# First norm applied to the products in one stage with the loading, a late wait for the last gate store, and keys and first tiles of U loaded in the query projection

## The chip, the cores and the metric

The kernel runs on one NeuronCore of a Trainium2 chip. Five engines work beside each other: TensorE (PE, with its weight loads as PEld), VectorE (DVE), ScalarE (ACT), GpSimd (POOL) and SyncE (SP), which here issues nearly all plain transfers. The metric is device time in microseconds (us) of one execution, lower is better; the time before is the median of three timed runs.

## The reference

One layer of a hybrid decoder serves a prompt of 512 tokens and 8 sequences of 8 sampled tokens together, T = 576 tokens of D_MODEL = 1024 values. Only these lines matter here:

```python
def rmsnorm(x, g):
    y = xf * lax.rsqrt(jnp.mean(xf * xf, -1, keepdims=True) + RMS_EPS)
    return (y * g).astype(x.dtype)

h = rmsnorm(x, lp['attn_norm'])
z = h @ lp['w_in']                  # columns of RWKV, of NSA, and of the merge gates
...                                 # RWKV-7 mixing and NSA attention from z, merged, x = x + merged @ w_out
# peer_ffn(rmsnorm(x, lp['ffn_norm']), lp), for each token:
q = (hb @ lp['peer_wq']).reshape(PEER_BLOCK, PEER_HEADS, 2, PEER_DK // 2)
s = jnp.einsum('thcd,hcnd->thcn', q, lp['peer_keys'])
...                                 # top 16 of each half, top 16 of their sums: 16 experts e of 16384 for each head
act = jax.nn.gelu(jnp.einsum('td,thkd->thk', hb, lp['peer_u'][e]))
out = jnp.einsum('thk,thkd->td', gate * act, lp['peer_v'][e])
```

The factor rsqrt(mean) belongs to a token, so it can be applied to x before a projection or to the products after it.

## The kernel before

Activations are kept transposed: 128 partitions hold 128 channels, KD = 8 such column parts make up the 1024 channels, and the 576 tokens lie along the free dimension, worked on in two halves of TH = 288. A weight tile is 128 output channels by 1024 inputs (512 KB) and stands in a ring of 4 (`WeightRing`). Products are made nearly in full precision from halves: each operand is split into a rounded `hi` and a rest `lo`, and `three_passes` multiplies hi x hi, hi x lo and lo x hi. So one weight tile takes 8 parts x 3 passes x 2 halves = 48 matmuls.

The program is a row of stages. Each stage is a Block with one instruction list for each engine, and a stage begins on every engine only when all have ended the one before. Inside a stage the order on an engine is the order of the code, and semaphores (`wait_ge`, `then_inc`) tie the engines together.

- `load_stage` loads x (8 parts) and small tables, ScalarE squares each part (L173), PE sums the squares over the channels with a matrix of ones into PSUM banks 0 and 1 (L178), and VectorE and ScalarE make rs = 1 / sqrt(mean) (L189, L184, L192).
- `project_stage` follows for z: VectorE scales a part of x by gain and rs (`normed`, L289), ScalarE rounds it to `h_hi` (L294), VectorE takes the rest `h_lo` (L298). PE takes the first two weight tiles part by part beside a small gate product (L395, L403), then tiles 2 to 23 one after the other. VectorE rounds and splits the weights (L346, L348), ScalarE copies each finished tile to z (L451). VectorE also makes the token shift `xs` in the last seven tiles (L356 to L359). At the end five transposes and two sigmoids turn the gate rows (L434, L454, L456). The same function serves two later projections, the query projection (`peer_wq`, 8 tiles, into q) among them.
- `search_stage` takes q against the keys (`scores`, L2245) and at the same time multiplies all 128 tiles of U by the last 320 tokens (`up_tile`, L2233), whose products go to DRAM as `dots`. U tiles stand in a ring of three (`UTiles`), with rounding on ScalarE (L2294) and the split on VectorE (L2390). SyncE loads the keys, two index tables and the first three U tiles at the head of the stage (L2200 to L2202, L2125). Later the stage builds a matrix of gates for the first 256 tokens and stores it in eight pieces of 2 MB (L2218), alternately from a buffer g and from the memory of q. At its end SyncE waits for all stores (L2222).
- `experts_stage` runs over the 128 tiles of U and V for the first 256 tokens (L2657, L2669), with the gate matrix loaded back (L2594) and used by VectorE (L2785), while GpSimd gathers single rows for the other 320 tokens (L2631, L2635), which PE mixes (L2685).
- `finish_stage` makes the last norm and the embedding gate.

## Time and profile before

| | us |
|---|---|
| median of 3 runs (2783.57 to 2787.4) | 2784.13 |
| the profiled execution | 2798.72 |
| its span, first to last instruction | 2796.9 |
| PE busy in it | 2546.8 (91%) |
| VectorE busy | 1495.4 (53%) |
| ScalarE busy | 1053.0 (38%) |
| GpSimd busy | 813.7 (29%) |

The stages around the change stand in the span so: loading from 0 to about 21.7, first projection to 196.9, query projection from 1159.0 to about 1222.1, search to about 1784.9, experts to about 2705. The mean granted clock of TensorE is 0.939 of full speed. A busy share is a mean over stages with different limits; what a seam between stages is worth is read from the timeline around it. The profiled execution is 14.6 us longer than the median of the timed runs.

### The profile page before, as it was taken

What the parts mean: (1) busy time and instruction counts of PE and PEld (TensorE: products, weight loads), DVE (VectorE), ACT (ScalarE), POOL (GpSimd) and SP (SyncE); (2) the same over time, 40 slices, a digit from 0 to 9 for tenths busy, and PEclk for the clock granted to TensorE, in tenths of its full rate; (3) what the DMA queues carried; (4) which work ended last, traced back from release to release, by engine and by line L of the source; (5) the groups of instructions that cost most, each with busy time, mean ns of one, the idle gap of its engine ahead of it and who ended that gap; (6) DMA issues with size and microseconds to landing.
All of it is one profiled execution on the core that took longest, in us unless ns stands there. A gap on an engine that the chain in (4) does not pass through costs nothing. (4 is left out here: it accounts for less than half of the span.)

```text
span 2796.9 us, 52287 instructions
## 1 busy us (share of the span) xinstructions
PE 2546.8 (91%) x20574; PEld 2154.5 (77%) x20574; DVE 1495.4 (53%) x3931; ACT 1053.0 (38%) x1851; POOL 813.7 (29%) x782
## 2 busy tenths in 40 slices
PE   7986887898965998799999989799999999999999
PEld 6985874786544987799999989677777777777768
DVE  3356444313754323448999976455555555555544
ACT  2123111213632120224444468544444444444442
POOL 0000000000000000001110188577767776777720
PEclk8997996897885999999999999899999999999999
DMA  3210000622202212135566646899999999999951
GB/s 116 83 43 22 4 5 17 191 86 65 74 14 83 76 53 68 61 98 183 184 188 185 191 151 219 299 369 373 353 358 346 361 364 358 346 355 356 364 207 44
DMA packets 208077, 511.28 MB, mean 183 GB/s; under 512 B 31970, under 2 KB 100322, under 8 KB 206370
## 3 DMA queue, kind: packets, MB, share of 16 engines
q1 hardware_dynamic: 151522, 340.04, 35.9%
q0 software_dynamic: 56320, 167.98, 16.0%
q8 instruction: 164, 2.69, 0.4%
q14 instruction: 71, 0.58, 0.1%
HBM read 463.49 MB, written 48.56 MB: 183 GB/s over the span
## 5 line engine op out<-in xcount | busy, mean ns | idle before, releaser
L2368 POOL TENSOR_TENSOR wide<-wide,sif 128x2048 f32<-128x2048 f32 (+1 forms) x10 | 52.7, 5268 | 1564.1 <-DVE wide L2484 1564.1
L2631 POOL DMA_INDIRECT dots<-dots,place x320 | 318.8, 996 | 182.1 <-issue 84.8
L2635 POOL DMA_INDIRECT v_row<-in_peer_v,expert x320 | 320.7, 1002 | 97.5 <-issue 97.5
L2233 PE MATMUL ps<-h_hi,u_hi 128*128 128x320 f32 x1024 | 321.4, 314 | 11.1 <-DVE u_lo L2390 11.1
L2233 PE MATMUL ps<-h_lo,u_hi 128*128 128x320 f32 x1024 | 317.7, 310 | 0.0
L2233 PE MATMUL ps<-h_hi,u_lo 128*128 128x320 f32 x1024 | 317.6, 310 | 0.0
L2657 PE MATMUL ps<-h_hi,u_hi 128*128 128x256 f32 x1024 | 298.6, 292 | 11.3 <-DVE u_lo L2766 11.3
L2657 PE MATMUL ps<-h_lo,u_hi 128*128 128x256 f32 x1024 | 290.7, 284 | 0.0
L2657 PE MATMUL ps<-h_hi,u_lo 128*128 128x256 f32 x1024 | 290.3, 283 | 0.0
L2774 DVE TENSOR_TENSOR v_lo<-v_raw,v_hi 128x256 fp32r<-128x256 f32 x512 | 183.5, 421 | 174.2 <-ACT v_hi L2715 174.2
L2657 PEld LDWEIGHTS ps<-h_hi,u_hi 128*128 128x128 f32 x1024 | 195.8, 191 | 84.8 <-issue 68.2
L2766 DVE TENSOR_TENSOR u_lo<-u_raw,u_hi 128x256 fp32r<-128x256 f32 x512 | 183.3, 422 | 117.4 <-ACT u_hi L2708 117.4
L2390 DVE TENSOR_TENSOR u_lo<-u_raw,u_hi 128x1024 fp32r<-128x1024 f32 x128 | 180.1, 1409 | 86.7 <-ACT u_hi L2294 86.3
L2669 PE MATMUL ps<-v_hi,w_hi 128*128 128x512 f32 x512 | 211.1, 412 | 1.5 <-DVE w_lo L2790 1.5
L2233 PEld LDWEIGHTS ps<-h_hi,u_hi 128*128 128x128 f32 x1024 | 193.2, 189 | 14.4 <-DVE u_lo L2390 13.8
L2669 PE MATMUL ps<-v_lo,w_hi 128*128 128x512 f32 x512 | 201.7, 394 | 0.0
L2657 PEld LDWEIGHTS ps<-h_lo,u_hi 128*128 128x128 f32 x1024 | 196.5, 192 | 5.2
L2669 PE MATMUL ps<-v_hi,w_lo 128*128 128x512 f32 x512 | 200.2, 391 | 0.0
L2657 PEld LDWEIGHTS ps<-h_hi,u_lo 128*128 128x128 f32 x1024 | 196.3, 192 | 0.0
L395 PE MATMUL ps<-h_hi,w_hi 128*128 128x288 f32 x768 | 169.0, 302 | 27.2 <-DVE w_lo L348 27.2
L2233 PEld LDWEIGHTS ps<-h_lo,u_hi 128*128 128x128 f32 x1024 | 193.3, 189 | 0.0
L2233 PEld LDWEIGHTS ps<-h_hi,u_lo 128*128 128x128 f32 x1024 | 193.1, 189 | 0.0
(497 smaller groups left out, 5319.3 us busy)
## 6 DMA issues: line engine op xcount, KB each, us to landing
u_raw<-in_peer_u SPq DMA_DIRECT2D x256, 512.0 KB, 7.1
v_raw<-in_peer_v SPq DMA_DIRECT2D x128, 512.0 KB
dots<-dots SPq DMA_DIRECT2D x128, 160.0 KB, 1.8
g<-gate_matrix SPq DMA_DIRECT2D x32, 512.0 KB, 9.1
wt<-in_w_in SPq DMA_DIRECT2D x24, 512.0 KB, 3.6
pages<-in_cmp_pages SPq DMA_DIRECT2D x64, 128.0 KB, 2.0
kv_pages<-in_sel_pages SPq DMA_DIRECT2D x64, 128.0 KB, 2.0
wt<-in_w_zg SPq DMA_DIRECT2D x16, 512.0 KB, 3.5
```

Of the source, the lines that this page charges most:

```text
L395: mm = nc.tensor.matmul(k.bank(2 * (n % ring) + h, TH), lhs, r[:, c, h * TH:(h + 1) * TH], start=c == 0 and m == 0, stop=c == KD - 1 and m ...
L2233: mm = nc.tensor.matmul(k.bank(j % 2, TX), lhs, r[:, c, TD:T], start=c == 0 and p == 0, stop=c == KD - 1 and p == 2)
L2368: nc.gpsimd.tensor_tensor(hot4, hot4, which, ALU.mult).then_inc(numbered, 1)
L2390: nc.vector.tensor_tensor(u_lo[:, j % RH], u_raw[:, j % RU], u_hi[:, j % RH].bitcast(F32), ALU.subtract).then_inc(parted, 1)
L2631: nc.gpsimd.indirect_dma_start(dots[:, s:s + 1], None, dots_flat, bass.IndirectOffsetOnAxis(f.place[:, s:s + 1], 0)).then_inc(d_got[s % SL ...
L2635: nc.gpsimd.indirect_dma_start(v_row(s), None, v_rows, bass.IndirectOffsetOnAxis(f.expert[:, s:s + 1], 0)).then_inc(v_got[s % SLOTS], 16)
L2657: mm = nc.tensor.matmul(up_bank(j), lhs, r[:, c, 0:TD], start=c == 0 and n == 0, stop=c == KD - 1 and n == 2)
L2669: mm = nc.tensor.matmul(k.bank(g), lhs, r, start=j == 0 and n == 0, stop=j == NT - 1 and n == 2)
L2766: last = nc.vector.tensor_tensor(u_lo[:, j % 2, part], u_raw[:, (NT + j) % RU, part], u_hi[:, j % 2, part].bitcast(F32), ALU.subtract)
L2774: last = nc.vector.tensor_tensor(v_lo[:, j % 2, part], v_raw[:, j % RV, part], v_hi[:, j % 2, part].bitcast(F32), ALU.subtract)
```

## The change

`load_stage` is gone. A new function `first_stage` loads x and makes the first projection. ScalarE rounds x times the gain to `h_hi`, VectorE takes the rest, and PE multiplies these without rs; the squares are summed beside the products in banks 4 and 5 (`SquareSums` gets a ring of 2). When a tile is finished, VectorE multiplies it by rs on the way from PSUM to z (`take`), and the gate rows are scaled likewise. ScalarE does all rounding of weights, and three rounded weight tiles are kept instead of two. `project_stage` loses the gates and the shift, and gets `coming`: SyncE loads the keys, the index tables and the first three U tiles behind the last weight tile of the query projection. The search ends without a wait for the last gate store from q's memory; SyncE waits for it in `experts_stage` after the first two V loads, ahead of the first gate loads, and ScalarE before it first writes `rows`. `rows` and an unused tile are placed so that what is written early lies elsewhere than the memory being stored.

```diff
+def first_stage(k, weights, rhs, dst, gates, shift):
...
+        @block.sync
+        def _(sp):
...
+            sp.dma_start(k.params[:], k.d["params"]).then_inc(params_in, 16)
+            load_x(0)
+            weights.load(sp, 0, 0)
+            sp.dma_start(gates[1].rearrange("p c n -> p (c n)"), gates[0]).then_inc(gate_w, 16)
+            load_x(1)
+            sp.dma_start(k.ones[:], k.d["ones"]).then_inc(ones_in, 16)
+            weights.load(sp, 1, 1)
+            for c in range(2, KD):
+                load_x(c)
+                if c in (4, 6):
+                    weights.load(sp, c // 2, c // 2)
...
+        @block.scalar
+        def _(act):
+            def high(n):
+                act.wait_ge(arrived[n % ring], 16 * (n // ring + 1))
+                if n >= RW:
+
+                    act.wait_ge(multiplied, n - RW + 1)
+                nc.scalar.activation(w_hi[:, n % RW], wt[:, n % ring], ACT.Copy).then_inc(rounded, 1)
...
+            for c in range(KD):
+                act.wait_ge(x_in[c], 16)
+                nc.scalar.activation(h_hi[:, c, :], k.x[:, c, :], ACT.Copy, scale=k.par("attn_norm", c)).then_inc(h_rounded, 1)
+                if c < 2:
+                    high(c)
+                sums.square(act, c)
+                if c == 5:
+                    high(2)
+            sums.root(act)
+            act.wait_ge(gate_mm, 1)
+            nc.scalar.activation(halves(g_rows[:]), k.ps[0:NGATE, 6:8, 0:TH], ACT.Copy).then_inc(gate_rows, 1)
+            for n in range(RW, ntiles):
+                high(n)
...
+        @block.vector
+        def _(dve):
...
+            def take(n):
+
+                dve.wait_ge(multiplied, n + 1)
+                nc.vector.tensor_tensor(halves(dst[:, n, :]), k.pair(2 * (n % ring)), halves(k.rs[:]), ALU.mult).then_inc(
+                    taken, 1)
...
+            sums.invert(dve, ch)
+            dve.wait_ge(gate_rows, 1)
+            nc.vector.tensor_tensor(g_rows[:], g_rows[:], k.rs[0:NGATE, :], ALU.mult).then_inc(gate_scaled, 1)
+            dve.wait_ge(prev_in, 16)
+            todo = [(12, 13)] + [(n, n + 1) for n in range(0, 12, 2)]
+            for n in range(RW, ntiles):
+                low(n)
+                take(n - RW)
+                if n - RW >= RCOLS and todo:
+                    last = shift_two(todo.pop(0))
...
+        @block.tensor
+        def _(pe):
...
+            for c in range(KD):
+                pe.wait_ge(h_lowered, c + 1)
+                if c == 0:
+                    pe.wait_ge(gate_parted, 1)
+                gate(c)
+                if c == 0:
+                    pe.wait_ge(ones_in, 16)
+                sums.sum(pe, c)
+                for n in range(2):
+                    if c == 0:
+                        pe.wait_ge(parted, n + 1)
+                    tile(n, c)
+            for n in range(2, ntiles):
+                pe.wait_ge(parted, n + 1)
+                if n == 2:
+
+                    pe.wait_ge(sums.mean, 1)
+                if n == 3:
+
+                    pe.wait_ge(gate_rows, 1)
+                if n >= ring:
+
+                    pe.wait_ge(taken, n - ring + 1)
...
 def project_stage
...
+            if coming is not None:
+                us, c = coming
+                sp.dma_start(c.keys.rearrange("p h n -> p (h n)"), k.d["keys"]).then_inc(c.loaded, 16)
+                sp.dma_start(c.iota[:], k.d["iota16"]).then_inc(c.loaded, 16)
+                sp.dma_start(c.slots[:], k.d["iota128"]).then_inc(c.loaded, 16)
+                for j in range(us.SIZE):
+                    us.load(sp, j)
...
 def search_stage
...
-            for e in range(2):
-                sp.wait_ge(g_stored[e], 16 * (TD // TB // 2))
+
+            sp.wait_ge(g_stored[0], 16 * (TD // TB // 2))
+            sp.wait_ge(g_stored[1], 16 * (TD // TB // 2 - 1))
...
 def experts_stage
...
             for j in range(RV):
                 load_v(j)
+
+            sp.wait_ge(g_stored[1], 16 * (TD // TB // 2))
             for i in range(RG):
                 load_g(i)
```

PE at the start of the program, before: the sums of squares (`sq,ones`) stand in a stage of their own, then the gate product (`g_hi`, `g_lo`) and the first tile's three passes.

```order
L178 MATMUL ps<-sq,ones 128x288 x16
L199 UNCONDITIONAL_BRANCH
L390 UNCONDITIONAL_BRANCH
L403 MATMUL ps<-h_hi,g_hi 24x288 x2
L403 MATMUL ps<-h_lo,g_hi 24x288 x2
L403 MATMUL ps<-h_hi,g_lo 24x288 x2
L395 MATMUL ps<-h_hi,w_hi 128x288 x2
L395 MATMUL ps<-h_lo,w_hi 128x288 x2
L395 MATMUL ps<-h_hi,w_lo 128x288 x2
```

PE at the start, after the change:

```order
L491 UNCONDITIONAL_BRANCH
L504 MATMUL ps<-h_hi,g_hi 24x288 x2
L504 MATMUL ps<-h_lo,g_hi 24x288 x2
L504 MATMUL ps<-h_hi,g_lo 24x288 x2
L176 MATMUL ps<-sq,ones 128x288 x2
L496 MATMUL ps<-h_hi,w_hi 128x288 x2
L496 MATMUL ps<-h_lo,w_hi 128x288 x2
L496 MATMUL ps<-h_hi,w_lo 128x288 x2
```

The 16 matmuls of the sums have moved into the eight columns, two behind each column's gate product, and two stage boundaries at the start have become one.

SyncE from the query projection (`peer_wq`) into the search, before; `u_raw` are the U tiles, `dots` the first store of a product:

```order
L245 DMA wt<-in_peer_wq 128x1024 x8
L309 UNCONDITIONAL_BRANCH
L2198 UNCONDITIONAL_BRANCH
L2200 DMA keys<-in_keys 128x1024
L2201 DMA iota<-in_iota 128x16
L2202 DMA slots<-in_iota 128x128
L2125 DMA u_raw<-in_peer_u 128x1024 x4
L2212 DMA dots<-dots 128x320
```

SyncE at the same place after the change:

```order
L204 DMA wt<-in_peer_wq 128x1024 x8
L286 DMA keys<-in_keys 128x1024
L287 DMA iota<-in_iota 128x16
L288 DMA slots<-in_iota 128x128
L2212 DMA u_raw<-in_peer_u 128x1024 x3
L268 UNCONDITIONAL_BRANCH
L2282 UNCONDITIONAL_BRANCH
L2212 DMA u_raw<-in_peer_u 128x1024
L2291 DMA dots<-dots 128x320
```

Six loads have moved ahead of the stage boundary, behind the eight weight loads; the fourth U load stays where it was.

SyncE from the search into the experts, before; `gate_matrix<-q` is the last gate store:

```order
L2218 DMA gate_matrix<-q 128x4096
L2163 UNCONDITIONAL_BRANCH
L2588 UNCONDITIONAL_BRANCH
L2591 DMA v_raw<-in_peer_v 128x1024 x2
L2594 DMA g<-gate_matrix 128x8x128 x2
```

SyncE at the same place after the change, with the semaphores that each row waits for:

```order
L2297 DMA gate_matrix<-q 128x4096 [waits h_rounded_26]
L2250 UNCONDITIONAL_BRANCH [waits g_stored0_155,x_in7_27,g_stored1_155,stored1_188,stored0_188]
L2669 UNCONDITIONAL_BRANCH [waits barrier_Pool_Activation_PE_DVE_SP_release]
L2672 DMA v_raw<-in_peer_v 128x1024 x2
L2675 DMA g<-gate_matrix 128x8x128 [waits g_stored1_155]
L2675 DMA g<-gate_matrix 128x8x128
```

The instructions stand as before, but the first gate load carries the wait for the last store; the wait at the search's end is for one store fewer.

## Rows read from the trace of the kernel before

**Rows 1.** Experts' window: its us, busy PE, PEld, DVE, ACT, POOL, PEclk, DMA, GB/s.

```profile
1885.00:1985.00 100.00, 100.00 (x653) 73.56 (x650) 52.56 (x153) 48.44 (x82) 71.71 (x72) 1.00 0.99 366
```

**Rows 2.** Windows: the first projection's start and its steady part.

```profile
21.65:37.50 15.85, 9.02 (x36) 7.60 (x37) 12.74 (x18) 6.68 (x9) 0.00 (x0) 0.50 0.62 208
53.00:200.00 147.00, 141.43 (x1061) 141.16 (x1061) 65.03 (x101) 19.06 (x30) 0.00 (x0) 0.99 0.21 70
```

**Rows 3.** Timeline, loading and first projection: start, us, engine, line, operation [idle before <-releaser].

```profile
4.66 2.21 ACT L173 ACTIVATE sq<-x 128x576 f32<-128x576 f32 x3 [2.67 <-DMA x<-in_x]
...
17.41 3.75 DVE L192 RECIPROCAL rs<-rs 128x576 f32<-128x576 f32 x1 [0.75 <-ACT rs L184]
...
26.39 0.65 PE L403 MATMUL ps<-h_hi,g_hi 128*24 128x288 f32 x2 [10.52 <-DVE g_lo L370]
...
33.19 0.68 PE L403 MATMUL ps<-h_hi,g_hi 128*24 128x288 f32 x2
...
37.51 0.47 PE L403 MATMUL ps<-h_hi,g_hi 128*24 128x288 f32 x2
...
53.32 0.53 PE L395 MATMUL ps<-h_hi,w_hi 128*128 128x288 f32 x2 [1.37 <-DVE w_lo L348]
...
194.40 0.65 ACT L451 ACTIVATE z<-ps 128x576 f32<-128x576 f32 x1 [5.75 <-PE ps L395]
195.07 1.28 ACT L454 ACT_TABLE_LOAD   x1
```

**Rows 4.** Timeline around the start of the search.

```profile
1159.00 25.69 SPq L245 DMA_DIRECT2D wt<-in_peer_wq  x8
...
1222.12 0.33 SPq L2200 DMA_DIRECT2D keys<-in_keys  x1
...
1231.05 0.64 PE L2233 MATMUL ps<-h_hi,u_hi 128*128 128x320 f32 x1 [0.86 <-DVE u_lo L2390]
...
1236.96 0.44 ACT L2301 ACTIVATE dots<-ps 128x320 f32<-128x320 f32 x1 [3.23 <-PE ps L2233]
...
1240.48 0.44 ACT L2301 ACTIVATE dots<-ps 128x320 f32<-128x320 f32 x1 [2.14 <-PE ps L2233]
...
1293.17 2.06 PE L2245 MATMUL ps<-keys,q 64*128 64x128 f32 x32
...
1307.86 0.42 PE L2233 MATMUL ps<-h_hi,u_hi 128*128 128x320 f32 x1 [1.79 <-DVE u_lo L2390]
```

**Rows 5.** Line 2222, SyncE's last waits of the search: ns, first and last start.

```profile
L2222 SPq EVENT_SEMAPHORE  x2: 28/28/28, 1778.6 to 1784.5; - x2
```

**Rows 6.** Timeline at the start of the experts.

```profile
1784.96 2.00 ACT L2708 ACTIVATE u_hi<-u_raw 128x1024 fp32r<-128x1024 f32 x2 [6.78 <-PEq L2163]
...
1787.53 0.58 PE L2657 MATMUL ps<-h_hi,u_hi 128*128 128x256 f32 x1 [11.27 <-DVE u_lo L2766]
...
1794.83 0.43 DVE L2785 TENSOR_TENSOR w<-act,g 128x256 f32<-128x256 f32 x1 [2.38 <-DMA g<-gate_matrix]
...
1796.98 0.50 PE L2669 MATMUL ps<-v_hi,w_hi 128*128 128x512 f32 x1 [1.47 <-DVE w_lo L2790]
...
1804.22 1.04 PE L2685 MATMUL ps<-v_row,dots 128*1 128x512 f32 x8 [2.75 <-DVE dots L2796]
```

**Rows 7.** Windows: one microsecond of the loading.

```profile
3.00:4.00 1.00, 0.00 (x0) 0.00 (x0) 0.00 (x0) 0.00 (x0) 0.00 (x0) 1.00 1.00 362
```

**Rows 8.** Line 2998, a product of 576 columns from PSUM and rs on VectorE.

```profile
L2998 DVE TENSOR_TENSOR sig<-ps,rs x7: 751/758/758, 2737.1 to 2784.6; 128x576 f32<-128x576 f32 x7
```

**Rows 9.** The chain that ended last: one sum of squares in the last stage.

```profile
2729.04 0.97 PE ps L178 x4
```

**Rows 10.** Line 2218, the eight gate stores: from issue to landing.

```profile
DMA to landing us min/median/max: 6.2/7.4/8.3
```

**Rows 11.** Windows: behind PE's stop of 2.75 us.

```profile
1804.22:1816.00 11.78, 11.78 (x71) 8.07 (x72) 6.54 (x21) 5.13 (x9) 9.11 (x9) 0.86 0.91 322
```

**Rows 12.** Waits of VectorE in the search: who, for whom, us in total, times, longest.

```profile
DVE u_lo L2390 <- ACT u_hi L2294: 86.3, 52, 19.3
```

More of the change, by code:

```diff
@@ L299, in rest, with project_stage @@
                                        ALU.subtract).then_inc(self.lowered, 1)
-def project_stage(k, weights, ntiles, gain, rhs, dst, gates=None, shift=None):
+def project_stage(k, weights, ntiles, gain, rhs, dst, coming=None):
     nc = k.nc
@@ L312, in project_stage @@
         norm = NormTiles(k, ctx, gain, rhs)
[L313 to L320 removed]
+        rounded, parted, multiplied, taken = k.sems(ctx, "rounded", "parted", "multiplied", "taken")
         block = ctx.enter_context(nc.Block())
@@ L378, in _ @@
                 norm.rest(dve, c)
-            todo = [] if shift is None else [(12, 13)] + [(n, n + 1) for n in range(0, 12, 2)]
-            if todo:
-                dve.wait_ge(prev_in, 16)
             for n in range(2, ntiles):
                 split(n)
-                if todo and n >= RCOLS + 2:
-                    last = shift_two(todo.pop(0))
-            assert not todo
-            if shift is not None:
-                ch.link(last)
         @block.tensor
@@ L398, in tile @@
                     mm.then_inc(multiplied, 1)
-            def gate(c):
-                for n, (lhs, r) in enumerate(three_passes(g_hi[:, c, :], g_lo[:, c, :], r_hi, r_lo)):
-                    for h in range(2):
-                        mm = nc.tensor.matmul(k.ps[0:NGATE, 6 + h, 0:TH], lhs, r[:, c, h * TH:(h + 1) * TH],
-                                              start=c == 0 and n == 0, stop=c == KD - 1 and n == 2)
-                if c == KD - 1:
-                    mm.then_inc(gate_mm, 1)
             for c in range(KD):
                 pe.wait_ge(norm.lowered, c + 1)
-                if gates is not None:
-                    if c == 0:
-                        pe.wait_ge(gate_parted, 1)
-                    gate(c)
                 for n in range(2):
@@ L419, in _ @@
                 pe.wait_ge(parted, n + 1)
-                if n == 3 and gates is not None:
-                    pe.wait_ge(gate_rows, 1)
                 if n >= ring:
@@ L427, in _ @@
                     tile(n, c)
-            if gates is not None:
-                pe.wait_ge(taken, ntiles - ring + 1)
-                for tt in range(5):
-                    n = min(P, T - tt * P)
-                    mm = nc.tensor.transpose(k.ps[0:n, 0, tt * NGATE:(tt + 1) * NGATE], g_rows[:, tt * P:tt * P + n],
-                                             k.ident[0:NGATE, 0:NGATE])
-                mm.then_inc(gate_turned, 1)
         @block.scalar
@@ L445, in _ @@
                 norm.round(act, c)
-            if gates is not None:
-                act.wait_ge(gate_mm, 1)
-                nc.scalar.activation(halves(g_rows[:]), k.ps[0:NGATE, 6:8, 0:TH], ACT.Copy).then_inc(gate_rows, 1)
             for n in range(ntiles):
@@ L2199, in _ @@
         def _(sp):
-            sp.dma_start(keys.rearrange("p h n -> p (h n)"), k.d["keys"]).then_inc(loaded, 16)
-            sp.dma_start(iota[:], k.d["iota16"]).then_inc(loaded, 16)
-            sp.dma_start(slots[:], k.d["iota128"]).then_inc(loaded, 16)
-            for j in range(RU):
-                us.load(sp, j)
             for j in range(max(NT, last_step + 1)):
@@ L2733, in take_rows @@
                     act.wait_ge(summed, 2 * b + half + 1)
+                    if b == 0 and half == 0:
+                        act.wait_ge(g_stored[1], 16 * (TD // TB // 2))
                     if b >= 2 and half == 0:
```

201 lines of the change are left out of this document (115 added, 86 removed).

## The prediction

> **What bounds the kernel now.** I read three views, in this order. First the windows: in the long stretches TensorE has no time to give. Where the experts run, PE is busy for 100.00 of 100 us at granted clock 1.00, with the DMA engines at 0.99 [rows 1]; in the first projection it stands at clock 0.99 while VectorE is busy for 65.03 of 147 us [rows 2]. A change that adds no matmul passes can therefore only win at the seams where PE stands still or runs slowly. The timeline of all engines shows such seams, and the change touches three. At the program's start PE has its first product at 26.39, after 10.52 us of idling, and until 37.50 it runs at clock 0.50, the lower of its two levels (1.2 and not 2.4 GHz) [rows 2, 3]. At the search's start its first tile of U comes at 1231.05, although the stage began at 1222.12 [rows 4]. At the experts' start it begins at 1787.53, and SyncE's waits at the search's end show why: the store of dots is in at 1778.6, the last gate store only at 1784.5 [rows 5, 6]. Last I read who waits for whom, for what becomes late when a seam closes.
>
> **Part 1: first stage.** Before, the norm stands ahead of all products: the squares' sum, the root, a reciprocal of 3.75 and a stage boundary, and only then the first weight tile is fetched. Now the products take x times the gain, the weights come with x, and the factor is applied when a tile leaves PSUM. The working of the new start:
> - First product. The first part of x was in at 4.66 behind one small table [rows 3]; it again has one ahead of it. Behind it come the first weight tile and the gate weights, 0.62 MB, at the 362 GB/s of that time [rows 7] 1.7 us; the gate weights' two splitting passes of 192 columns take less than 1.0 by the 0.76 of a pass over 576 [rows 8], and I take 1.0. PE starts at 7.4. At the 208 GB/s of the later burst [rows 2] it would be 8.7.
> - One column (a gate product, a sum of squares, two tiles) is 18 pairs of halves. At the low level they took 37.51 - 33.19 = 4.32 [rows 3]; at the high one, 22 tiles of 48 matmuls took 194.40 - 53.32 = 141.1, so 6.41 a tile, 0.134 a matmul, and 18 take 2.40. The sum of squares, formerly a stage of its own, adds 0.97 at the high level [rows 9] and, as twice that, 1.94 at the low one. I take the first column wholly low, 6.3, and seven high, 7 x 3.37 = 23.6.
> - So tile 2 starts at 7.4 + 6.3 + 23.6 = 37.3 and not at 53.32: **16.0 us less**. Whether later parts of x arrive in time: all of x and four weight tiles are 4.7 MB, at 208 GB/s in by about 26, and the last column begins at 33.9.
>
> What is late next: tile 2 needs banks 4 and 5, where the squares were summed; they are read within 0.76 (the same pass, from PSUM) while the last column's two tiles, 1.6, still run. Tile 3 needs VectorE to have done the mean, the gate rows' scaling (not shown; 0 to 0.76, I take 0.76) and its split (0.76 x 1024/576 = 1.35), round ScalarE's root (0.76) and the reciprocal (3.75 [rows 3]): 7.4 in all, begun 1.6 before tile 2, so done 5.8 into its 6.41. If that slips by a microsecond it costs the excess, once. From then on the 22 tiles cost 6.41 as before: VectorE gives 22 roundings to ScalarE and gets 24 takes of 0.76.
>
> At the stage's end ScalarE no longer copies z (195.07 - 194.40 = 0.67) nor loads a table after it (1.28) ahead of the gates' sigmoids [rows 3]; the load has room while the last tiles run. Between 0.67 and 1.95; the five transposes before the sigmoids and VectorE's last take remain, so I take **1.5**.
>
> **Part 2: keys and U in the query projection.** SyncE issues the three tables and three tiles of U behind the last weight load, whose issue ended at 1184.7 [rows 4], so they are in long before 1222. Six issues move past nothing else; the weight loads are all ahead of them. The scores then start at 1222.2 and take 2.06 at the high clock [rows 4]. The first U tile needs rounding and a split, for which the experts' start shows 1787.53 - 1784.96 = 2.57 [rows 6]: PE begins it at 1224.7. It takes 3.52 (1240.48 - 1236.96), so its copy comes at 1228.2 and not at 1236.96: **8.7 us less**. Of this 2.4 is clock: before, that tile took 5.91 because PE had stood still. Now PE stands for about 1 us between the stages; after a stop of 1.47 the following 24 matmuls took 4.49 and stayed high [rows 6]. If the clock falls after all, scores and first tile take twice as long and 3.1 is left of the 8.7. For later steps the order is as before: a U load waits for the copy of a product and moves with PE.
>
> **Part 3: the late wait for the last gate store.** SyncE leaves the search at 1778.6 and not 1784.5 [rows 5], so rounding, splitting, the V loads and GpSimd's gathers start 5.9 earlier. New is the wait ahead of the gate loads; behind it on SyncE stand those loads and the next loads of U and V, none of which anyone needs in the next microseconds except the first gate load, which VectorE already waited for before (2.38, until 1794.83) [rows 6].
> - Two U tiles, before 1787.53 to 1795.51, now end at 1789.6.
> - The last store took 6.3 to land with little beside it; the eight of its kind took 6.2 to 8.3 [rows 10], and now V loads and gathers run beside it. I take 6.9, at 1785.1. The gate load followed the boundary by 9.9 before; the V loads ahead of it are now in the queue early, so I give it 8.3: VectorE goes on at 1793.4 and PE 2.15 later, at 1795.55.
> - PE has then stood for 5.95 us. After a stop of only 2.75 it ran the next 11.78 us at 0.86 [rows 6, 11], a loss of 1.65. So its next 24 matmuls take not 4.49 but about 6.7, to 1802.2.
> - The gathered dots, which PE waited for until 1804.22, come 5.9 earlier, at 1798.3: no wait there. That leaves 2.0, and the 1.65 of slow clock behind the former stop is not paid again: **3.6 us less**. The bounds: 5.9 if the gate load comes with the rest; a loss of 1 if the store takes 8.3 and the load after it gets 3 slower too.
>
> With 8.3 for the store and 9.3 for the load after it, 1.2 of the 3.6 is left. The Trainium skill ("DMA: Bandwidth & Descriptors", Queues, rings and completion order) says that each DMA engine takes turns between the queues that have work, packet by packet. By that rule the gathers, which now overlap the store's second half, take a share from it, and the total would be 27.4 and not 29.8; no row of before shows a gather beside this store.
>
> **Sum.** 16.0 + 1.5 + 8.7 + 3.6 = 29.8 us. The profiled execution took 2798.72 with a span of 2796.9, so 2768.9 in its terms; the median of the three timed runs is 14.6 lower, and I take the sum from it: 2784.13 - 29.8 = 2754.3. All that lies between is bounded by PE, so it moves along.
>
> **Rivals.**
> - *The clock stays low longer.* Two more columns at the low level cost 2 x 2.9, and the search's start pays its 5.6 again: 18.4 less, 2765.7. For it: between 26.39 and 37.50 PE worked 11 us at 0.50 [rows 2, 3]. Against it: there it stopped twice for operands; now each column's operands come well ahead.
> - *The search's lead is lost to VectorE.* PE waited 1.79 for VectorE's split at 1307.86 [rows 4]; if VectorE can't follow, the 2.4 of clock are waited away there: 27.4 less, 2756.7. Against it: VectorE itself waited 86.3 - 19.3 = 67 us for rounded tiles in this stage [rows 12], so it can catch up.
> - *The gate loads come no earlier* (the store at 8.3): also 2756.7.
> - *The change does not do what it says at the search*: the U tiles land, but the stage starts no earlier because another engine arrives late at the boundary: 21.1 less, 2763.0. Nothing in the rows names such an engine.
> - *Slower.* Freeing the banks passes from a nearly idle ScalarE to VectorE, where it stands behind a split that waits for ScalarE's rounding. If PE had to stand for this chain at each of the 22 tiles, 1.35 a tile would eat the gain and from 1.6 on the kernel is slower: 2 us a tile gives 2784.1 - 29.8 + 44 = 2798. It needs a chain of 8.0 us per tile; VectorE's mean was 65.03 / 147 x 6.41 = 2.8 [rows 2], the take adds 0.76 in place of a cast, and the split runs two tiles ahead.
>
> **How the numbers follow.** My case has 0.58; clock 0.16; VectorE in the search 0.10; gate loads 0.10; no earlier start 0.03; slower 0.02; no change 0.01. The first, third and fourth lie between 2750 and 2760. Upwards the range takes in the low clock, 2766. Downwards the bounds are a first column that turns high midway (1.5 more), 0.4 at the stage's end and 2.3 at the experts: 2750, and I set 2749. A measurement of this kernel can tell 0.2%, 5.6 us, from no change; all cases but the last two pass that: faster 0.97, same 0.01, slower 0.02.
>
> **What would show it.** In the new profile: PE's first product at 7 to 9, tile 2 at about 37 and no PE wait in the 22 tiles after it; the gap between the query projection and the scores near 1 us, and the copy of the first U product about 6 us after the stage begins; SyncE's V loads right behind the last gate store, VectorE waiting for the gate load longer than 2.38, no PE wait at the first gathered rows. Wrong would be: a column above 4 us after the first, PE waiting for takes, a first U tile at the low clock, or experts that begin 6 us earlier and end no earlier.

## The result, and the profile after

The changed kernel took 2768.23 us (median of four runs, 2767.38 to 2771.63) against 2785.77 before (four runs, 2783.57 to 2794.07): ratio 0.9934, 95% interval 0.9911 to 0.9957. A second set gave 2767.88 against 2790.16, ratio 0.9913 (0.9894 to 0.9932). So it is faster, by 17.5 and 22.3 us in these two sets, but not by the 29.8 us of the forecast: 2768.2 lies above 2754.3 and above the end of the range, 2766.

The profiled executions say something else: spans of 2796.9 before and 2769.5 after, so 27.4 less. The experiments below are mostly about these two numbers, 27.4 in a pair of traces and some 20 in timed runs.

The windows of the changed kernel that answer to [rows 2]: us, busy PE, PEld, DVE, ACT, POOL, granted clock, DMA share, GB/s, for the first column, the seven others, and 36.80 to 159.70.

```profile
8.15:13.41 5.26, 5.26 (x22) 4.25 (x23) 4.08 (x5) 4.20 (x6) 0.00 (x0) 1.00 1.03 406
13.41:36.80 23.39, 23.39 (x156) 20.69 (x154) 5.67 (x7) 8.91 (x12) 0.00 (x0) 1.00 0.35 123
36.80:159.70 122.90, 122.90 (x924) 122.90 (x923) 62.75 (x90) 22.65 (x23) 0.00 (x0) 1.00 0.23 74
```

PE does not stand still once it has begun: busy time equals the window in all three. The seven columns take 3.34 each at clock 1.00, so the two more at the low level that the first rival had are not there. The timeline of the same stage, against [rows 3]: start, us, engine, line, operation, idle time before it and what ended it.

```profile
8.15 0.64 PE L504 MATMUL ps<-h_hi,g_hi 128*24 128x288 f32 x2 [8.15 <-DVE g_lo L471]
8.60 0.68 PE L504 MATMUL ps<-h_lo,g_hi 128*24 128x288 f32 x2
...
13.41 0.43 PE L504 MATMUL ps<-h_hi,g_hi 128*24 128x288 f32 x2
13.68 0.42 PE L504 MATMUL ps<-h_lo,g_hi 128*24 128x288 f32 x2
...
36.80 0.43 PE L496 MATMUL ps<-h_hi,w_hi 128*128 128x288 f32 x2
...
36.94 3.75 DVE L190 RECIPROCAL rs<-rs 128x576 f32<-128x576 f32 x1 [0.75 <-ACT rs L182]
...
41.40 1.21 DVE L441 TENSOR_TENSOR w_lo<-wt,w_hi 128x1024 fp32r<-128x1024 f32 x1
...
159.74 1.28 ACT L432 ACT_TABLE_LOAD   x1
...
178.19 0.25 ACT L432 ACTIVATE gates<-ps 128x96 f32<-128x96 f32 x1 [17.16 <-PE ps L541]
```

PE starts at 8.15 and not at 26.39, tile 2 at 36.80 and not at 53.32. The reciprocal of 3.75 stands where it did not stand before, beside tile 2, and the split behind it is done at 42.6, before PE needs it. The table load is 18 us ahead of the sigmoid that wants it.

The search's start, against [rows 4], and PE's first wait for VectorE in it:

```profile
1202.40 0.65 ACT L352 ACTIVATE q<-ps 128x576 f32<-128x576 f32 x1 [5.70 <-PE ps L323]
...
1203.36 2.06 PE L2325 MATMUL ps<-keys,q 64*128 64x128 f32 x32 [0.99 <-PEq L268]
...
1205.77 0.41 PE L2313 MATMUL ps<-h_hi,u_hi 128*128 128x320 f32 x1 [0.36 <-DVE u_lo L2470]
...
1209.60 0.44 ACT L2381 ACTIVATE dots<-ps 128x320 f32<-128x320 f32 x1 [1.32 <-PE ps L2313]
...
1280.54 0.41 PE L2313 MATMUL ps<-h_hi,u_hi 128*128 128x320 f32 x1 [1.76 <-DVE u_lo L2470]
```

PE stands for 0.99 and 0.36 us between two stages, its scores take 2.06, and the copy of the first product follows the last copy of q by 7.20 us. The wait for VectorE is as long as before (1.79, now 1.76).

The start of the experts, against [rows 6]:

```profile
1752.59 0.32 SPq L2297 DMA_DIRECT2D gate_matrix<-q  x1
1753.52 1.62 SPq L2672 DMA_DIRECT2D v_raw<-in_peer_v  x2
...
1754.28 1.16 POOL L2714 DMA_INDIRECT dots<-dots,place  x1 [17.20 <-POOLq L2250]
...
1756.12 0.58 PE L2740 MATMUL ps<-h_hi,u_hi 128*128 128x256 f32 x1 [5.47 <-DVE u_lo L2852]
...
1761.65 1.02 SPq L2675 DMA_DIRECT2D g<-gate_matrix  x2
...
1771.35 0.43 DVE L2871 TENSOR_TENSOR w<-act,g 128x256 f32<-128x256 f32 x1 [5.79 <-DMA g<-gate_matrix]
...
1773.51 0.80 PE L2752 MATMUL ps<-v_hi,w_hi 128*128 128x512 f32 x1 [9.74 <-DVE w_lo L2876]
```

V loads and gathers do start behind the store, and PE begins 5.47 us after its last work and not 11.27. But the last store, which had landed after 6.2 (the least of the eight in [rows 10]), now lets the gate load go only after 9.06; VectorE has its gates 9.70 after that, and PE, which had stood for 1.47 at this place, stands for 9.74.

### The profile page after: what moved, and what is told of

Same layout as the page of the kernel before. It is cut to its first block and busy times, and to the rows that moved or that the text cites. A ratio compares the mean times of both kernels' runs of the same rounds, so it can differ in the third digit from the quotient of the medians.

```text
span 2769.5 us, 52269 instructions
## 1 busy us (share of the span) xinstructions
PE 2535.2 (92%) x20574; PEld 2145.6 (77%) x20574; DVE 1491.3 (54%) x3926; ACT 1061.0 (38%) x1849; POOL 810.9 (29%) x782
## 5 line engine op out<-in xcount | busy, mean ns | idle before, releaser
L2740 PEld LDWEIGHTS ps<-h_hi,u_hi 128*128 128x128 f32 x1024 | 195.1, 190 | 79.0 <-issue 68.2
L2313 PEld LDWEIGHTS ps<-h_hi,u_hi 128*128 128x128 f32 x1024 | 192.7, 188 | 14.5 <-DVE u_lo L2470 13.9
L2740 PEld LDWEIGHTS ps<-h_hi,u_lo 128*128 128x128 f32 x1024 | 195.6, 191 | 0.0
L2798 ACT ACTIVATE v_hi<-v_raw 128x1024 fp32r<-128x1024 f32 x128 | 135.6, 1059 | 131.5 <-PE ps L2752 124.0
```

Source lines behind the costliest of these rows:

```text
L2313: mm = nc.tensor.matmul(k.bank(j % 2, TX), lhs, r[:, c, TD:T], start=c == 0 and p == 0, stop=c == KD - 1 and p == 2)
L2740: mm = nc.tensor.matmul(up_bank(j), lhs, r[:, c, 0:TD], start=c == 0 and n == 0, stop=c == KD - 1 and n == 2)
L2798: nc.scalar.activation(v_hi[:, j % 2], v_raw[:, j % RV], ACT.Copy).then_inc(v_rounded, 1)
```

## The experiments

**What one trace is worth.** The first four ran on one chip: the kernel before once more, and each part of the change alone. The later runs are on three other chips, each with runs of the kernel before beside them; its medians on the four chips are 2787.70 to 2790.16.

`same`: no edit.

> The kernel before, unchanged. Its first profiled execution took 2798.72 us, 14.6 more than the median of its timed runs, while the changed kernel's profiled execution took 2771.63, within 4 us of its other runs; traced against traced the change saves 27.4 us, timed against timed 17.5. Theory 'one long execution': the profiled execution of before was long at a seam that the change removes (the start and the first projection, the start of the search, the start of the experts), because everywhere else both traces have equal steps; a second profile then has a span near 2782 and is shorter by some 14 at one or two of these seams. Rival 'the profile always adds': the second profile takes 2797 again. Rival 'the stretches between': the second profile is shorter in stretches that the change leaves alone (197 to 1159, the experts' 130 tiles). Timed, all expect 2784 to 2788 and a ratio of 1.000.

Median 2789.73 in 12 runs, ratio 1.0006 (0.999 to 1.0022); the trace has a span of 2781.1, not 2797. It is not shorter at one seam: set against the first trace it gains 1.2 us by 50, 10 by 460 and 16 by the search's start, in steps, 12.3 of the 15.8 between the first projection's end and the last product of the query projection. So neither the first theory nor "the profile always adds" holds; the third did, for most of it. Runs of this kernel simply lie far apart: 73 runs of it, timed beside the experiments on four chips, go from 2776.76 to 2799.55, median 2788.74; 34 of them on one chip from 2780.34 to 2797.22. In 57 runs (45 of these and the 12 of this copy) the time follows the time at the low clock, worked out from each run's span and mean granted clock: 0.37 us per us, correlation 0.84. The three runs given at first, 2784.13, were a low sample, and the profiled execution, 2798.72, an extreme one.

`first`: the first stage alone; keys and U loaded in the search, which waits for the last store.

```diff
-  project_stage(k, ring, KD, "ffn_norm", h, q, coming=(us, consts))
+  project_stage(k, ring, KD, "ffn_norm", h, q)
...
-  sp.wait_ge(g_stored[1], 16 * (TD // TB // 2 - 1))
+  sp.wait_ge(g_stored[1], 16 * (TD // TB // 2))
```

> Part 1 alone: the first stage of the changed kernel, the keys and tiles of U loaded at the head of the search, the search waiting for the last gate store. In the traces this part is worth 18.1 us up to the end of the first projection. If it is worth that in timed runs, 2786 - 18 = 2768, and nothing is left for parts 2 and 3. Theory 'one long execution' with the excess at the start: 18.1 - 10 to 14, so 2778 to 2782. With the excess shared in proportion over the three parts (17.5 / 27.4): 11.6 less, 2774.

2775.82 (11 runs), ratio 0.9949 (0.9934 to 0.9964): 14.2 us less by the ratio, 13.1 by the medians, with an uncertainty of 4.

`search`: load stage and first projection as before, the six loads in the query projection, the search's wait as before.

> Part 2 alone: loading stage and first projection as before, the keys, index tables and first three U tiles loaded behind the last weight of the query projection, the search waiting for the last gate store. In the traces the first product of U came 8.6 us earlier, and 1.6 of it were lost where PE waits for VectorE's split. If that holds in timed runs, 7.0 less: 2779. In proportion to the timed gain 4.5 less: 2781.5. If the excess stood here: under 2 less, 2784 or more. The forecast had 8.7 less: 2777.

2782.88 (12 runs), ratio 0.9982 (0.9967 to 0.9997): 5.0 less, with an uncertainty of 4.

`late`: only the wait for the last store as in the change.

> Part 3 alone: the wait for the last gate store moved behind the first two V loads of the experts, all else as before. In the traces the experts came out 0.9 us ahead, because the last store took 9.0 us and not 6.9 and the gate load after it 9.7. If that holds in timed runs: 0.9 less, 2785, which can't be told from no change. The forecast had 3.6 less: 2782. If the excess stood at this seam (the profiled execution of before had an unusually long start of the experts), slower than before: 2786 to 2792.

2785.73 (12 runs), ratio 0.9996 (0.9981 to 1.0011): not to be told from no change; the ratio makes it 1.1. The three together, each from its ratio and the 2788.87 of that set, are 20.3. That is the gain that was measured for the whole; it is the traced sum that is too large for timed runs.

**More runs of the change, and its third part.** `again` is the changed kernel.

> The changed kernel once more. The kernel before had a median of 2784.1 in its first three runs but of 2788.9 in 34 later ones that lie between 2780 and 2797; stage by stage, the traces of four executions with the old and two with the new form of each part give 16.3 us for part 1 (first stage's end at 195.2 on average, now 178.9), 7.5 for part 2 (last q copy to last dots copy 553.2, now 545.7) and 1.1 for part 3 (last dots copy to the experts' 17th product 134.06, now 132.95): 24.9. Theory 'scatter': both kernels scatter by some 5 us from run to run through stretches at the low clock in the middle stages, four runs of the changed kernel were too few, and its centre is 2788.9 - 24.9 = 2764; ratio 0.991. Rival 'a floor': its runs keep to 2767 to 2771 as before, median 2768, and a part of the traces' saving is given back elsewhere; ratio 0.9925.

2767.88 in six runs; with the first four, 2762.74 to 2771.63 and a median of 2768.2. The median is the rival's. The ratio, 0.9913, is the theory's, because the kernel before ran slower in this set (2790.16); its interval holds both. Against the median of the 73 runs the ten are 20.5 less, with an uncertainty of 2, so 4 of the traced 24.9 us are missing. The ten keep to 9 us, where 11 runs of the kernel before on the same chip spread over 16.

`gath_late`: the gathers wait for the store.

```diff
+  pool.wait_ge(g_stored[1], 16 * (TD // TB // 2))
   for s in range(SLOTS):
       fetch_dots(s)
```

> The changed kernel, but GpSimd waits for the last gate store before its first gather. In the changed kernel the store took 9.0 us with gathers and two V loads beside it, the gate load behind it 9.7, and PE stood for 9.74. Theory 'the gathers take from the store': it lands in about 7.0, the gate load takes 8 to 9, PE's stop is 6 to 7.5; the rows are gathered 8 us later, so PE may wait for the first ones instead, by up to 3. Rival 'the V loads': the store stays at 9.0 and PE's stop at 9 to 10.

One run, 2771.34. Its SyncE, VectorE and PE rows at the same place:

```profile
1748.01 0.32 SPq L2297 DMA_DIRECT2D gate_matrix<-q  x1
1748.94 1.62 SPq L2672 DMA_DIRECT2D v_raw<-in_peer_v  x2
1756.95 1.01 SPq L2675 DMA_DIRECT2D g<-gate_matrix  x2
...
1761.19 0.43 DVE L2872 TENSOR_TENSOR w<-act,g 128x256 f32<-128x256 f32 x1 [0.62 <-DMA g<-gate_matrix]
...
1763.61 0.80 PE L2753 MATMUL ps<-v_hi,w_hi 128*128 128x512 f32 x1 [3.93 <-DVE w_lo L2877]
...
1774.22 1.88 PE L2769 MATMUL ps<-v_row,dots 128*1 128x512 f32 x8 [4.78 <-DVE dots L2883]
```

From store to gate load it is 8.94 without a single gather beside it: gathers are not needed to slow the store. The load is faster: from its issue to VectorE 4.24 us and not 9.70, where the first gather starts only 0.27 us behind it and not 7.4 us ahead of it. PE then waits 4.78 for the rows instead, and from the last dots copy to the experts' 17th product it takes 137.3 us, not 133. The rival had the store's time; neither had PE's stop, 3.93.

`v_late`: V loads behind the first gate load.

```diff
-  for j in range(RV): load_v(j)
   sp.wait_ge(g_stored[1], 16 * (TD // TB // 2))
-  for i in range(RG): load_g(i)
+  load_g(0)
+  for j in range(RV): load_v(j)
+  load_g(1)
```

> The changed kernel, but the two V loads of the experts' start are issued behind the first gate load and not ahead of the wait for the last gate store. Theory 'the gathers take from the store': the store takes 8.5 to 9 as before, the gate load follows at once and VectorE gets its gates as early or 1 us earlier, but V comes 10 us later and PE waits for the split of V: its stop is 10 to 14. Rival 'the V loads': the store lands in 7.0, PE's stop is still 9 to 12 since V is now late.

One run, 2766.88. The store landed after 8.5, with gathers and without V loads, and PE waited for V:

```profile
1744.88 0.32 SPq L2297 DMA_DIRECT2D gate_matrix<-q  x1
1753.43 0.38 SPq L2675 DMA_DIRECT2D g<-gate_matrix  x1
...
1768.37 0.79 PE L2751 MATMUL ps<-v_hi,w_hi 128*128 128x512 f32 x1 [12.34 <-DVE w_lo L2875]
```

Its gate load, with gathers beside it and V loads behind it, landed 7.5 after its issue. So V loads alone (8.9), gathers alone (8.5) or both (9.0) cost the store 2 to 3 us, each alone from one trace; with neither it took 6.2 or 6.3 in each trace of the old order. (Both cost 9.0 in four traces of the full kernel, 7.4 in one where the middle was left out.)

`split`: of the last store, the columns of the first eight tiles go first; the first two gate loads wait for these alone.

```diff
+  sp.dma_start(k.g_dram[s][:, 0:AHEAD * TB], flat[:, 0:AHEAD * TB]).then_inc(g_ahead, 16)   # search, AHEAD = 8
...
+  load_v(0)                                             # experts
+  sp.wait_ge(g_ahead, 16)
+  sp.wait_ge(g_stored[1], 16 * (TD // TB // 2 - 1))
+  load_g(0)
+  load_v(1)
+  load_g(1)
+  sp.dma_start(k.g_dram[TD // TB - 1][:, AHEAD * TB:], last_g[:, AHEAD * TB:N_KEYS * TB]).then_inc(g_stored[1], 16)
```

> The changed kernel, but the last gate store is cut in two: the columns of the first eight expert tiles (128 KB) go first, the first two gate loads wait for these alone, and the other 1.9 MB are stored behind them, waited for ahead of the third gate load. Theory 'PE waits for the store's landing': the first piece lands in 2.5 to 3.5 us, the gate load comes some 5 us earlier than now, PE's stop of 9.74 shrinks to 2 to 5, and from the last dots copy to the experts' 17th product it takes 126.5 to 129 and not 132.95; timed 4 to 6 us under the changed kernel. Rival 'the bytes are the limit': store, gate loads, V, U and gathers all have to move, so the wait moves to V, U or the gathered rows and the 132.95 stay within 1.

2763.29 (six runs), ratio 0.9901 (0.988 to 0.9922), whose interval holds the 0.9913 of the changed kernel. The piece landed after 1.7, and PE no longer waits for gates:

```profile
1746.60 0.58 PE L2750 MATMUL ps<-h_hi,u_hi 128*128 128x256 f32 x1 [5.47 <-DVE u_lo L2862]
1755.31 0.50 PE L2762 MATMUL ps<-v_hi,w_hi 128*128 128x512 f32 x1 [0.18 <-DVE w_lo L2886]
1766.97 1.89 PE L2778 MATMUL ps<-v_row,dots 128*1 128x512 f32 x8 [7.19 <-DVE dots L2892]
```

The stop of 9.74 is now 0.18, and twelve microseconds on there is one of 7.19 for gathered rows. The stretch from the last dots copy to the 17th product is 132.7 us against 133.0: the rival. The wait has moved to the gathered rows; that the bytes are what limits it is argued from this, not shown.

**The seams without the middle.** The recurrence and the attentions were left out of both kernels.

```diff
-  rwkv_prepare_stage(k)
-  rwkv_chunks_stage(k)
-  rwkv_finish_stage(k)
...
-  compress_stage(k)
-  prompt_attention_stage(k, cached)
-  sample_attention_stage(k, cached)
+  clear_stage(k)                       # k.on is set to zero
```

> The kernel before without the recurrence and the two attentions (their results are replaced by zeros or by z; outputs are wrong for that). What is left runs from the first projection through the gate projection, merge, query projection, search and experts. The full kernel scatters from 2780 to 2800 from run to run, and its time follows the clock (57 runs: 0.37 us per us of low clock, correlation 0.84). Theory 'the scatter comes from the middle stages, where PE starts and stops': without them the scatter falls to within 6 us. Rival 'it comes from the seams that the change touches': it stays near 20. The pair with the next run tells what the seams alone are worth.

> The changed kernel with the same stages left out. Traces give 24.9 us for the three seams (16.3, 7.5 and 1.1), ten timed runs of the full kernel 21. Theory 'the seams are worth 25 and the middle gives some back through its clock': 24 to 26 us under the run with the same cut of the kernel before. Rival 'the seams are worth 21': 20 to 22 under it. The forecast's 29.8 would need 29 to 31.

`cut_before` 2096.95 (2095.93 to 2098.49), `cut_after` 2069.67 (2067.45 to 2070.51), five runs each: 27.3 us less. The scatter falls to 3 us (2 to 8 in all five kernels with this cut), where 11 full runs of the kernel before on the same chip spread over 17: most of it comes from the middle. The 27.3 lies in none of the three ranges expected, and near the forecast's 29.8 only by luck. Windows from the end of the gates' sigmoids to the last copy of q, `cut_before` and `cut_after`:

```profile
195.16:518.80 323.64, 282.83 (x1824) 264.95 (x1824) 115.91 (x135) 51.96 (x79) 0.00 (x0) 0.93 0.19 66
178.33:502.42 324.09, 283.74 (x1824) 265.87 (x1824) 116.01 (x136) 51.96 (x78) 0.00 (x0) 0.94 0.21 72
```

The first seam is worth 16.8 here and what lies between the seams takes the same time. But from the last dots copy to the experts' 17th product it goes from 135.1 to 130.9, 4.2 less, where the full traces have 1.0. The transfers at the experts' start differ in these kernels: with other results behind the middle, other experts can be picked and gathered. From issue to landing of the first gate loads, the kernel before and `cut_before`:

```profile
DMA to landing us min/median/max: 8.9/8.9/8.9
DMA to landing us min/median/max: 6.2/7.6/9.0
```

The first one lands after 6.2 and not 8.9. So the 27.3 isn't the full kernel's three seams without the stretch between them; it has a third part of its own.

`split_rest`: as `split`, with the other 1.9 MB stored at the experts' second step.

> The changed kernel with the last gate store cut in two as before, but the other 1.9 MB are stored only at the second step of the experts, behind its loads. With the cut alone the gate load came 10.8 us earlier, but PE then stood for 7.19 us for the gathered rows, beside which the 1.9 MB were stored. Theory 'these bytes delay the gathers': that wait shrinks to 1 to 4, the clock does not fall behind it, and from the last dots copy to the experts' 17th product it takes 124 to 128 and not 132.7. Rival 'the gathers need that long by themselves': PE stands for 6 to 8 us again and the stretch stays at 131 to 133; a third outcome is that ScalarE waits for the later store before its first rows, which would show as a stop of PE some 40 us after the last dots copy.

2766.28 (six runs), ratio 0.9924 (0.9904 to 0.9945). PE's stops:

```profile
1769.38 1.72 PE L2779 MATMUL ps<-v_row,dots 128*1 128x512 f32 x8 [4.74 <-DVE dots L2893]
1781.66 1.04 PE L2779 MATMUL ps<-v_row,dots 128*1 128x512 f32 x8 [2.71 <-ACT rows L2834]
```

The wait for rows shrinks from 7.19 to 4.74, between the two ranges, and the third outcome comes beside it: 2.71 for ScalarE, which may not write its rows before the late store is in. The stretch is 131.3, in the rival's range.

**Does one part give back?** Four more runs, since 6 us were still without a place.

> Parts 2 and 3 of the change on the old loading stage and first projection. With the middle stages cut the whole change gave 27.3 us (2096.95 to 2069.67), in the full kernel 21 (2789.2 in 57 runs to 2768.2 in ten). Theory 'part 1 gives 6 back in the recurrence, where PE then finds the clock low for longer' (from the gates' sigmoids to the first product of U 1013.5 us in four traces with the old first stage, 1019.5 in seven with the new one): parts 2 and 3 keep their 9 to 12, so 2777 to 2780, and from the sigmoids to the last q copy the trace shows 1006 to 1025 with no preference for the upper end. Rival 'any shift gives it back': 2782 to 2785.

`no_first` (parts 2 and 3 on the old first stage): 2779.2 (12 runs, 2769.37 to 2787.83), ratio 0.9973 (0.9957 to 0.9989). That is inside 2777 to 2780, where the theory put it, but 8.5 under the kernel before in the same set (2787.7), and 7.5 by the ratio: less than the 9 to 12 that parts 2 and 3 were to keep.

> Part 1 alone, with the recurrence and the attentions left out as in the other cut kernels (outputs are wrong for that). In full it gave 14 us with an uncertainty of 3. Theory 'the seam itself is worth the traced 16.3 to 16.8': 2080 to 2081 against 2096.95. Rival 'the seam is worth less than traced': 2083 or more.

2082.54 (2077.11 to 2084.09): 14.4 less than `cut_before`, between the two numbers expected; its trace has the sigmoids end at 178.18 where `cut_before` has 195.16, 17.0 less, so this run doesn't separate them. It does say something on the theory of `no_first`, as it gives each part a worth with and without the middle (us less, from medians; the first row has an uncertainty of 2, the others of about 3):

| | full kernel | middle left out |
|---|---|---|
| whole change | 20.5 | 27.3 |
| part 1 alone | 13.1 (14.2 by the ratio) | 14.4 |
| parts 2 and 3 on top of part 1 | 7.6 | 12.9 |

Part 1 is worth about the same in both. What differs is parts 2 and 3, whose seams lie behind the middle. So the timed runs don't show that the middle gives back what part 1 gains; most of the 6.8 between 20.5 and 27.3 goes with parts 2 and 3, and the traces show 3.2 of it at the other start of the experts (4.2 against 1.0). (The two runs of the lower rows without the middle are on two chips, on which the kernel before differs by 0.4.)

> The changed kernel with the last gate store cut in two, and the recurrence and attentions left out (outputs are wrong for that). In full it was timed 5 us under the changed kernel, but its trace gains only 0.3 us from the last dots copy to the experts' 17th product. Theory 'the wait has only moved to the gathered rows': within 1.5 of the changed kernel with the same cut, 2068 to 2071. Rival 'the timed gain is real': 2064 to 2066.

> As the run before, with the other 1.9 MB stored only at the experts' second step (recurrence and attentions left out, outputs wrong for that). In full its trace showed 131.3 us where the changed kernel has 133, with PE waiting 4.7 for gathered rows and 2.7 for the late store. Theory 'the gathers and the bytes at the experts' start are the limit': 1 to 2 under the changed kernel with the same cut, 2067.5 to 2069. Rival 'no gain': 2069 to 2071.

2070.28 and 2070.62, against 2069.67 for `cut_after`: neither variant of the store is worth anything there. That the 5 us that `split` showed in full were scatter is likely by this and by its trace, but not shown, since the experts' start differs.

The traces point the other way. Their windows over the recurrence go from the end of the gates' sigmoids to one and the same instruction of ScalarE (its 121st after them). Kernel before, first trace:

```profile
196.68:491.00 294.32, 226.59 (x4987) 191.56 (x4988) 141.88 (x307) 61.65 (x121) 0.00 (x0) 0.86 0.05 16
```

`same`:

```profile
195.46:481.26 285.80, 218.73 (x4987) 186.29 (x4988) 141.51 (x307) 61.32 (x122) 0.00 (x0) 0.88 0.05 17
```

`no_first`:

```profile
195.00:475.71 280.71, 213.63 (x4987) 183.47 (x4988) 141.47 (x307) 61.32 (x121) 0.00 (x0) 0.90 0.05 17
```

The changed kernel, and the changed kernel `again`:

```profile
178.51:472.45 293.94, 225.80 (x4987) 191.18 (x4988) 142.02 (x308) 61.70 (x121) 0.00 (x0) 0.86 0.05 16
```

```profile
179.47:471.02 291.55, 223.02 (x4987) 189.39 (x4988) 141.84 (x308) 61.70 (x120) 0.00 (x0) 0.86 0.05 16
```

The instructions are the same, 4987 matmuls; the granted clock is 0.86 to 0.90, and what differs is the time at the lower of its two levels. All full traces, from the timeline rows of the named instructions (us; means below). The second column is the traced execution's time less the median of its kernel's own timed runs (for the kernel before, of the 73):

| trace | execution against median | sigmoids end | recurrence | sigmoids to last q copy | q copy to last dots copy | to 17th product of the experts |
|---|---|---|---|---|---|---|
| before | +10.0 | 196.7 | 294.3 | 1024.5 | 553.3 | 133.9 |
| same | -6.8 | 195.5 | 285.8 | 1012.2 | 551.6 | 133.9 |
| late (parts 1, 2 old) | -10.6 | 193.0 | 280.8 | 1006.4 | 553.5 | 132.9 |
| search (1, 3 old) | -8.0 | 195.6 | 287.0 | 1010.7 | 544.9 | 133.7 |
| no_first (1 old) | -6.6 | 195.0 | 280.7 | 1009.4 | 543.2 | 133.2 |
| first (2, 3 old) | +0.7 | 179.2 | 291.2 | 1017.9 | 554.4 | 134.8 |
| after | +3.4 | 178.5 | 293.9 | 1023.9 | 546.5 | 133.0 |
| again | +1.7 | 179.5 | 291.6 | 1021.0 | 546.2 | 133.2 |
| gath_late, v_late | one run each | 178.7, 178.1 | 290.4, 290.0 | 1020.3, 1016.6 | 545.3, 546.5 | other order |
| split, split_rest | -1.9, +0.3 | 178.3, 178.1 | 290.5, 290.4 | 1016.4, 1020.4 | 544.8, 546.5 | other order |
| mean of old form | -4.4 | 195.1 | 285.7 | 1012.7 | 553.2 | 134.1 |
| mean of new form | +0.8 | 178.6 | 291.1 | 1019.5 | 545.5 | 133.1 |

With the old first stage the recurrence took 280.7 to 294.3 us in five traces, with the new one 290.0 to 293.9 in seven. The mean is 5.4 longer, and 6.9 up to the query projection's end. But four of the five traced executions of the old form were 7 to 11 us under the median of their kernel, and the stretch from the sigmoids to the last q copy follows that column closely (correlation 0.98 in the old form, 0.92 in five of the new). A straight line through each set gives 1016.3 and 1018.7 for an execution at its median: 2.4 longer, not 6.9. That is an estimate from five points each; the rest of the 6.9 lies in which executions were traced.

## Why the prediction was wrong

- **"I take the sum from it", the median of three timed runs: the step that failed by most.** Three runs gave 2784.13; 73 give 2788.74. That is 4.6 us of the miss, without any part of the mechanism. The prediction named the 14.6 between that median and the profiled execution, and still took the median as it stood.
- **Experts: the term that was mis-sized.** 3.6 forecast, 1.0 measured in the traces. The term had 6.9 us for the store and 8.3 for the load behind it; they took 9.0 and 9.7, so PE stood for 9.74 and not for 5.95. The rival "gate loads come no earlier" had 8.3 and 9.3 and was nearer. That the gathered rows are not waited for held. The Trainium skill ("DMA: Bandwidth & Descriptors", Queues, rings and completion order) has each DMA engine take turns between queues by packet; by that rule the gathers take from what runs beside them. The trace agrees for the gate load (4.24 where the gathers only begin, 9.70 where they run already), not for the store (8.9 without, 9.0 with).
- **First stage: right in its mechanism, a little large.** 17.5 forecast; 18.2 in the first pair of traces, 16.5 in the means, 14.2 in timed runs of this part alone, with an uncertainty of 4. PE started at 8.15 (7.4 forecast), the first column took 5.26 (6.3), the seven others 23.39 (23.6), tile 2 came at 36.80 (37.3), VectorE was done with the split for tile 3 5.8 us later, as worked out, and the 22 tiles waited for nothing. The column's "18 pairs of halves" are 18 matmuls, nine pairs; its sum goes by the 18. The slower rival, PE paced by VectorE's takes, is out.
- **Search: right in its mechanism, sized from one trace.** 8.7 forecast; 8.55 in the pair, from 15.75 to 7.20 between the last q copy and the first product's copy. Other traces of the old order have 13.05 to 15.93, so the term is not worth as much in every execution. To the last dots copy the means give 7.7; timed alone it was 5.0, with an uncertainty of 4. VectorE did not take the lead away.
- **"All that lies between is bounded by PE, so it moves along": not settled.** The prediction put this stretch at nothing. The instructions moved along; by the means of the traces their time grew by 6.9 us, at executions of equal standing by an estimated 2.4, and the timed runs of part 1, worth 13.1 to 14.2 with the middle and 14.4 without, show nothing given back.

By the means and that estimate: 2788.7 - 16.5 - 7.7 - 1.0 + 2.4 = 2765.9; measured 2768.2 in ten runs. Forecast and result differ by 13.9: 4.6 for the base, 1.0 each in the first two terms, 2.6 in the third, an estimated 2.4 between the seams, and 2.3 without a place, about the uncertainty of the 20.5.

The low-clock rival's 2765.7 came nearest, by luck: it put the low clock into two more of the first stage's columns and into the search's first product, where no trace of the new form shows it. And the two first traces seemed to bear the sum out only because of the executions that were traced: the one of the kernel before was 10.0 us above its median, the one of the changed kernel 3.4; of the 27.1 us between their times that leaves 20.5.

What stays open: whether the recurrence takes longer behind the new first stage, and why the clock stays low there for longer in some executions than in others. The ranges of the two forms overlap, the estimate of 2.4 is small against the scatter, most traces of the two forms are from different chips, and no run changed the clock alone.

## What to carry to other kernels

Before a few microseconds are taken from a profile, find out how far executions of the unchanged kernel lie apart, and where; three runs and one trace of a kernel that scatters by its clock are a poor base. Before two traces are compared, set the time of each traced execution against the median of its own kernel's runs: a stretch that scatters can otherwise look longer behind a change only because of the executions that were traced. Leaving that stretch out of both kernels brought the scatter here from 17 us to between 2 and 8, but check that what is left still does the same work. And where many transfers meet, a wait that is removed can come back at the next thing that has to be loaded, as it did here in `split` and `split_rest`.

## What the runs showed of the hardware

- A store of 2 MB landed 6.2 to 6.3 us after its issue when nothing was issued behind it, 8.9 with two loads of 0.5 MB behind it in the same queue and no gather at all, and 8.5 with gathers and no such loads. The Trainium skill ("DMA: Bandwidth & Descriptors", Queues, rings and completion order) has a semaphore's increment land only after the engine's earlier writes, across its queues; no run here isolates what that costs the store.
- In the first column of the changed kernel pairs of gate products start 0.45 us apart, in the second 0.27, though the granted clock of both windows is 1.00. In the kernel before, where the granted clock is 0.50, such pairs start 0.48 apart (rows below). So the first column seems to begin at the low level, which its 1.00 does not show. The Trainium skill ("TensorE: Matmul & The Clock Gate", Seeing it yourself) says that the trace's clock events are not to be trusted fully and want a cross-check; these rows agree.

```profile
33.19 0.68 PE L403 MATMUL ps<-h_hi,g_hi 128*24 128x288 f32 x2
33.67 0.68 PE L403 MATMUL ps<-h_lo,g_hi 128*24 128x288 f32 x2
```

- Executions of one unchanged program on four chips lay 23 us apart (73 runs), and 17 us on one of them (34 runs), with the same instructions in each; in 57 runs on two chips their time followed the low clock, 0.37 us per us of it. The changed kernel's ten runs lie within 9.
